# A decoder block in one kernel: attention with its queries in reverse order, a new place for a search, and transposes in halves of the array

## The chip, the cores and the metric

The kernel runs on one core of a Trainium2 chip. Its five engines are TensorE (PE, with PEld for its weight loads), VectorE (DVE), ScalarE (ACT), GpSimd (POOL) and SyncE (SP), which here only issues transfers. The metric is the time of one execution on the device, in microseconds; the less the better.

## The reference

One decoder block over 512 tokens of width 1024, in float32. Cut to what matters here:

```python
h = rms_norm(x, attn_norm)
(a_q, c_k, c_v, s_k, s_v, w_k, w_v, a_g, b_q, b_ckv, i_q, i_k, i_w, g_a, g_b) = split(h @ w_in)
...
# sparse attention: an indexer scores all keys for each query, the best 128 are kept
act = relu(einsum('bthd,bsd->bths', iqb, ik) * idx_scale)
score = where(causal, einsum('bths,bth->bts', act, iwb), NEG)
sel = top_k(score, 128)[1]
s = einsum('bthd,btnd->bthn', qb, k_sel) * scale + tab[rel_bucket(t - sel)]
...
merged = sigmoid(g_a) * (o_a @ w_branch_a) + sigmoid(g_b) * (o_b @ w_branch_b)
x = x + merged @ w_out
# mixture of experts: top 4 of 32, in blocks of 128 rows
hu = xb @ w_gate_up[e] + b_gate_up[e]        # 1024 -> 2048
y = clamped_swiglu(hu) @ w_down[e] + b_down[e]
```

All 16 heads add a bias that depends only on the distance between query and key. Tokens are handled in four tiles of 128.

## The kernel before

Every product in float32 that counts is made of three products of a faster format: ACT copies a weight unit of 1 MB (128 rows of 2048) into `w_hi`, DVE subtracts to get `w_lo` (line 925), and TensorE runs hi·hi, hi·lo and lo·hi (lines 340 to 342). Two `w_hi` and two `w_lo` buffers alternate, so unit u can be split only when unit u-2 is used up.

**Projection.** `project_group` runs over six groups of columns of `w_in`, two units each (`G_CKV`, `G_IQ`, `G_BQ`, `G_AQ`, `G_CS`, `G_W`). Between them stand small jobs that go through two spare PSUM banks in a fixed order, the list `AUX`: TensorE makes one, ACT copies it out (line 690), and the next but one may start. Among them are 16 biases: POOL loads each group of four heads from memory as an overlapped (Hankel) table, one row per query and shifted by one, but its rows come in the wrong direction, and `flip_bias` (line 432) turns the order of its 128 rows over with a product by the flipped identity, in full float32. Eight stand before `G_BQ`, eight behind it.

**Indexer.** Within `G_BQ`, `index_pair` makes 24 score products (three query tiles by eight heads), two at a time on the two halves of the array's rows; ACT applies `relu` (line 735), DVE adds each to the tile's score table (`add_index`, lines 968 and 971). A pair waits for the relu of the pair before, and a relu for the addition four back (`idx_added`). POOL then cuts the causal part of a table (line 328). The search for the best 128 keys takes 16 rounds for each table: a MAX8 (line 931) and a MATCH_REPLACE8 (line 935), 48 rounds in all. `ROUNDS_AT` says how many stand at which place of DVE's program: 36 before attention, the other 12 one by one between the first items of attention. All engines run their instructions in program order.

**Attention.** 104 items (a head and a query tile, or a compressed item for four heads) go through a loop: scores on TensorE, bias and row maximum on DVE (line 1038), exponential on ACT, scaling on DVE (line 1065), transposes on TensorE, values.

**Merge and output.** Ten products; the last, `last_group(t)`, adds its tile to x and feeds the norm, the router and the experts (`turn_tile`, `logits_tile`). It starts when both of its weight units are split.

**Experts.** 32 experts, one block of 128 rows each, in `whole_step`. Step s runs gate and up of expert s (8 units of 12 products, lines 1467 to 1469), adds the bias (`add_bias`, four products on halves of the array's rows), and then runs down of expert s-1 (4 units). Ahead of unit 2 TensorE transposes the activations of the expert before (`act_turn`), ahead of unit 5 the gathered rows of the next (`x_turn`), eight transposes of 128x128 each (line 1472). ACT and DVE split each into hi and lo (lines 1709 and 1935) between the units' own splits (lines 1704 and 1930).

Of the kernel before, what the change touches and what calls it, by code (L numbers as in the profile page):

```python
# [24 lines left out]
F32 = mybir.dt.float32  # L25
# [7 lines left out]
P = 128  # L33
# [35 lines left out]
def pre_moe(nc, io, sb, sem, bank, mem):  # L69
# [31 lines left out]
    hankel = [sb(f"hankel{i}", [P, 4, S], 140 + 8 * i) for i in range(2)]  # L101
# [45 lines left out]
    hankel_loaded = [sem(f"hankel_loaded{i}") for i in range(2)]  # L147
# [62 lines left out]
    def unit_width(u):  # L210
# [3 lines left out]
    AUX = ["vec0", "vec1", "ik", "ckvT", "kv"] + [f"bias{h}" for h in range(2 * NH)] \  # L214
        + ["ck", "cv"] + [f"bqT{c}" for c in range(4)] + [f"aqT{c}" for c in range(4)] \
        + ["hid", "kT0", "kT1", "kcvc", "kT2", "kT3", "kT4", "kcT"]
# [57 lines left out]
    ROUNDS_AT = dict(bq_normed=10, unit8=7, aq_normed=4, unit10=7, unit11=2, windows=0, k_normed=6)  # L274
    EARLY_ROUNDS = sum(ROUNDS_AT.values())
# [25 lines left out]
    def pool(pl):  # L301
# [9 lines left out]
        pl.affine_select(out=row_ok[:], in_=row_ok[:], compare_op=ALU.is_ge, fill=0.0, base=-31,  # L311
                         pattern=[[0, 1]], channel_multiplier=1).then_inc(consts_made, 1)
# [4 lines left out]
        for q in range(4):  # L317
            if q >= 2:
                pl.wait_ge(aux_made, AUX.index(f"bias{4 * q - 5}") + 1)
            src = bass.AP(io["vec_dram"].tensor, 4 * q * 5 * P, [[1, P], [5 * P, 4], [1, S]])  # L320
            pl.dma_start(hankel[q % 2][:], src).then_inc(hankel_loaded[q % 2], 16)
            if q == 1:
                pl.wait_ge(aux_out, AUX.index("ik") + 1)
                pl.dma_start(ikT[HD:P, :], ikT[0:HD, :]).then_inc(ik_copied, 16)
        for qi in range(1, NT):
            pl.wait_ge(idx_added, qi * NH)
            part = score[qi][:, qi * P:(qi + 1) * P]
            pl.affine_select(out=part, in_=part, compare_op=ALU.is_ge, fill=MASKED, base=0,
                             pattern=[[-1, P]], channel_multiplier=1).then_inc(causal_cut, 1)
# [7 lines left out]
    def tensor(te):  # L337
# [104 lines left out]
        project_group(G_IQ)  # L442
        te.wait_ge(normed, NT + 1)
# [10 lines left out]
        flip_bias(range(0, 8))  # L454
        project_group(G_BQ)
        flip_bias(range(8, 16))
# [23 lines left out]

        te.wait_ge(normed, NT + 4)
# [169 lines left out]
        def last_group(t):  # L651
            _, _, c, us = MERGE[9]
            if t == 0:
                te.wait_ge(branch_out, 16)
                te.wait_ge(w_lo_made, us[1] + 1)
            for i, u in enumerate(us):
                for kk in range(4):
                    a = (mT_hi[:, 4 * i + kk, t * P:(t + 1) * P], mT_lo[:, 4 * i + kk, t * P:(t + 1) * P])
                    m = mm3(bank[:, 4 + t, :], a, wt(u, kk, 0, 512), i == 0 and kk == 0, i == 1 and kk == 3)
                if i == 1 or t == 0:  # L660
                    m.then_inc(proj_step, 1)

        last_group(0)
        last_group(1)
        mem["turn_tile"](te, 0)
        last_group(2)
        mem["turn_tile"](te, 1)
        mem["logits_tile"](te, 0)
        last_group(3)


    def scalar(ac):
# [64 lines left out]
        for g in range(NG):  # L737
# [5 lines left out]
            for t in range(NT):  # L743
# [5 lines left out]
                if g == G_CKV:  # L749
# [3 lines left out]
                    ac.activation(iw[:, t, :], b[:, P:P + NH], ACT.Copy, scale=NH ** -0.5).then_inc(proj_out, 1)  # L753
                elif g == G_IQ:
                    ac.activation(iqT[:, t, :], b, ACT.Copy).then_inc(proj_out, 1)
# [6 lines left out]
                else:  # L762
                    ac.activation(k_rows[:, t, 2:4, :], b[:, 0:P].rearrange("p (h d) -> p h d", h=2), ACT.Copy).then_inc(act_step, 1)
                    ac.activation(v_win[:, t, :], b[:, P:2 * P], ACT.Copy).then_inc(act_step, 1)
                    ac.activation(gates[:, t, :], b[:, 2 * P:2 * P + 3 * NH], ACT.Sigmoid).then_inc(proj_out, 1)
# [7 lines left out]
            elif g == G_IQ:  # L773
                aux_copy("ckvT", ckvT[:], aux("ckvT"))
# [3 lines left out]
                for h in range(8):  # L778
                    aux_copy(f"bias{h}", bias[:, h, :], aux(f"bias{h}"))
            elif g == G_BQ:  # L780
                ac.wait_ge(proj_out, 12)
                square_rows(bq_rows[:])
                for h in range(8, 16):
                    aux_copy(f"bias{h}", bias[:, h, :], aux(f"bias{h}"))
# [5 lines left out]
            elif g == G_CS:  # L790
# [3 lines left out]
                for c in range(4):  # L794
                    aux_copy(f"bqT{c}", bqT[:, c, :], aux(f"bqT{c}"))
                for c in range(4):
                    aux_copy(f"aqT{c}", aqT[:, c, :], aux(f"aqT{c}"))
# [15 lines left out]

        copy_kT(0)
# [71 lines left out]
    def o_view(dst, g):  # L886
# [3 lines left out]
                bank[:, 6 + g % 2, 0:2 * P].rearrange("p (h q) -> p h q", h=2))  # L890


    def vector(ve):
# [81 lines left out]

        def rounds(place):
            for r in range(rounds_done[0], rounds_done[0] + ROUNDS_AT[place]):
                top8_of(r)
                take_top8(r)
            rounds_done[0] += ROUNDS_AT[place]  # L980
# [4 lines left out]
        for n in range(16):  # L985
            add_index(n)
        split_unit(6)
        for n in range(16, N_RELU):
            add_index(n)
        split_unit(7)  # L990
# [79 lines left out]
        ve.wait_ge(aux_out, len(AUX))  # L1070
        for n in range(N_ITEMS + 5):
# [60 lines left out]
def moe(nc, io, out, sb, sem, bank, mem):  # L1132
# [114 lines left out]
    ACT_TURN, X_TURN = 2, 5  # L1247
    ACT_ROWS_AT, X_ROWS_AT = ACT_TURN + 3, X_TURN + 3
# [37 lines left out]


# [177 lines left out]
    def tensor(te):  # L1465
# [69 lines left out]

        def x_transpose(e_round, p, event, first=False):
            te.wait_ge(gathered[p], e_round)
            rows_out(event, xg[p], first)

        def gate_up_step(s, p, x_event_end, act_turn=None, x_turn=None, base=None):  # L1540
            te.wait_ge(rowsT_lo, x_event_end)
            for m in range(GU):
# [4 lines left out]
                if m == X_TURN and x_turn is not None:  # L1547
                    x_turn()
# [7 lines left out]
            add_bias(pick[p]).then_inc(hu_made, 1)  # L1556

# [65 lines left out]
        def more_rows_out(n, src, first):  # L1623

            for b in range(2):
                for c in range(4):
                    i = transpose(bank[:, 6 + b, c * P:(c + 1) * P], src[:, (4 * b + c) * P:(4 * b + c + 1) * P])
                i.then_inc(more_rowsT, 1)
# [39 lines left out]
    def scalar(ac):  # L1668
# [37 lines left out]
        def rows_hi(event, dst):  # L1706
            for b in range(2):
                ac.wait_ge(rowsT_made, event + b + 1)
                ac.activation(dst[:, 4 * b:4 * b + 4, :], bank[:, 6 + b, :].rearrange("p (c q) -> p c q", c=4), ACT.Copy)\
                    .then_inc(rowsT_hi, 1)  # L1710
# [27 lines left out]
        rows_hi(0, xT_hi[0])  # L1738
# [4 lines left out]
        rows_hi(2, xT_hi[1])  # L1743
# [14 lines left out]
        def whole_step(s, p, last=False):  # L1758

            for m in range(AHEAD if isinstance(s, int) and s == 1 else 0, 12):  # L1760
                if m == 3 and not (isinstance(s, int) and s == 1):
                    y_rows(s - 2, p, wait=not (isinstance(s, int) and s < 4))
                if m == ACT_ROWS_AT:
                    if isinstance(s, int) and s == 1:
                        ac.wait_ge(base_stored[2], 16)
                    rows_hi(4 * s, aT_hi)
                if m == X_ROWS_AT and not last:
                    rows_hi(4 * s + 2, xT_hi[1 - p])
                split(s, p, m)
            sigmoid(s)  # L1770
# [11 lines left out]
        rows_hi(4 * NE - 2, aT_hi)  # L1782
# [3 lines left out]
        def more_acts(e, column, n):  # L1786
            def rows(first, dst):
                for b in range(2):
                    ac.wait_ge(more_rowsT, 4 * n + (0 if first else 2) + b + 1)
                    ac.activation(dst[:, 4 * b:4 * b + 4, :], bank[:, 6 + b, :].rearrange("p (c q) -> p c q", c=4), ACT.Copy)\  # L1790
                        .then_inc(more_rows_hi, 1)
# [96 lines left out]
    def vector(ve):  # L1888
# [43 lines left out]
        def rows_lo(event, dst, dst_hi):  # L1932
            for b in range(2):
                ve.wait_ge(rowsT_hi, event + b + 1)
                ve.tensor_tensor(dst[:, 4 * b:4 * b + 4, :], bank[:, 6 + b, :].rearrange("p (c q) -> p c q", c=4),  # L1935
                                 dst_hi[:, 4 * b:4 * b + 4, :].bitcast(F32), ALU.subtract).then_inc(rowsT_lo, 1)
# [29 lines left out]
        rows_lo(0, xT_lo[0], xT_hi[0])  # L1966
        for m in range(2, 5):
            split(0, 0, m)
        rows_lo(2, xT_lo[1], xT_hi[1])
# [136 lines left out]
```

## Time and profile before

| what | value |
|---|---|
| time, median of 3 runs | 1786.28 us (1785.56 to 1786.69) |
| the profiled execution | 1782.51 us |
| its span, first to last instruction | 1780.4 us |
| TensorE busy | 1679.6 us (94%) |
| VectorE busy | 1369.5 us (77%) |
| ScalarE busy | 1139.5 us (64%) |
| mean granted TensorE clock | 0.965 |

The profiled execution took 2.1 us more than its span. Busy time of TensorE counts pipelined products that overlap, so its share says only that it is hardly ever without work. By stages: projection to about 210 us, attention to 405, merge and output to 590, routing and the first expert to 650, the loop over experts to the end.

### The profile page before, as it was taken

The numbers are of one execution on the slowest core, as the hardware profiler recorded it, in microseconds if no ns is written. First come the engines' busy times: TensorE is split into PE (matmuls) and PEld (weight loads), VectorE is DVE, ScalarE is ACT, GpSimd is POOL, SyncE is SP. The second block draws the span as 40 slices with busy tenths as digits, with TensorE's granted clock in tenths as the row PEclk, the third lists the DMA queues.
The fourth block names the chain that finished last, engine by engine and source line by source line (L and its number), as shares of the span: only waits on it lengthen the run. The fifth ranks groups of instructions, "written<-read, shape, count | busy, mean of one in ns | idle before, by whom it ended". The sixth has DMA issues, their size and how long they took to land. (4 is left out here: it accounts for less than half of the span.)

```text
span 1780.4 us, 23527 instructions
## 1 busy us (share of the span) xinstructions
PE 1679.6 (94%) x8030; PEld 1326.1 (74%) x8030; DVE 1369.5 (77%) x1441; ACT 1139.5 (64%) x1155; POOL 212.3 (12%) x236
## 2 busy tenths in 40 slices
PE   5999887879998899999999999999999999999995
PEld 4658654448887778888888888888888888888884
DVE  3259676562335769999999999999999999999983
ACT  3443456562223377777777777777777777777773
POOL 0000000000000211111111211121112111211110
PEclk9999889699999799999999999999999999999998
DMA  7411300004225599999999999999999999999990
GB/s 221 133 37 38 118 1 25 1 1 142 95 95 192 194 315 362 377 364 371 373 375 364 366 376 371 371 375 374 367 370 371 378 368 365 377 375 366 365 370 20
DMA packets 107203, 468.11 MB, mean 263 GB/s; under 512 B 17595, under 2 KB 19835, under 8 KB 74380
## 3 DMA queue, kind: packets, MB, share of 16 engines
q1 hardware_dynamic: 93696, 442.54, 65.7%
q0 software_dynamic: 11344, 24.32, 5.3%
q8 instruction: 32, 0.52, 0.1%
q10 hardware_dynamic: 2108, 0.53, 0.1%
q14 instruction: 23, 0.19, 0.0%
HBM read 459.82 MB, written 23.11 MB: 271 GB/s over the span
## 5 line engine op out<-in xcount | busy, mean ns | idle before, releaser
L1930 DVE TENSOR_TENSOR lo<-raw,hi 128x2048 fp32r<-128x2048 f32 x384 | 869.9, 2296 | 91.4 <-ACT hi L1704 89.1
L1704 ACT ACTIVATE hi<-raw 128x2048 fp32r<-128x2048 f32 x384 | 733.1, 1918 | 159.5 <-PE bank L1469 159.5
L1467 PE MATMUL bank<-hi,xT_hi 128*128 128x512 f32 x1024 | 406.6, 397 | 6.0 <-issue 3.4
L1469 PE MATMUL bank<-hi,xT_lo 128*128 128x512 f32 x1024 | 401.1, 392 | 0.0
L1468 PE MATMUL bank<-lo,xT_hi 128*128 128x512 f32 x1024 | 400.4, 391 | 0.0
L1467 PEld LDWEIGHTS bank<-hi,xT_hi 128*128 128x128 f32 x1024 | 193.4, 189 | 44.9 <-issue 3.8
L1469 PEld LDWEIGHTS bank<-hi,xT_lo 128*128 128x128 f32 x1024 | 193.2, 189 | 41.0
L1468 PEld LDWEIGHTS bank<-lo,xT_hi 128*128 128x128 f32 x1024 | 193.7, 189 | 38.4
L1467 PE MATMUL bank<-hi,aT_hi 128*128 128x512 f32 x512 | 203.9, 398 | 2.6 <-DVE aT_lo L1935 2.6
L1469 PE MATMUL bank<-hi,aT_lo 128*128 128x512 f32 x512 | 200.1, 391 | 0.0
L1468 PE MATMUL bank<-lo,aT_hi 128*128 128x512 f32 x512 | 199.9, 390 | 0.0
L925 DVE TENSOR_TENSOR w_lo<-w_raw,w_hi 128x2048 fp32r<-128x2048 f32 (+2 forms) x28 | 59.7, 2131 | 121.8 <-ACT w_hi L704 121.5
L1392 POOL DMA_INDIRECT out<-ybuf,dest_col x32 | 51.1, 1596 | 668.1 <-ACT ybuf L1728 668.1
L1467 PEld LDWEIGHTS bank<-hi,aT_hi 128*128 128x128 f32 x512 | 96.5, 188 | 33.1 <-issue 11.2
L704 ACT ACTIVATE w_hi<-w_raw 128x2048 fp32r<-128x2048 f32 (+2 forms) x28 | 50.0, 1784 | 108.8 <-PE bank L342 108.8
L1469 PEld LDWEIGHTS bank<-hi,aT_lo 128*128 128x128 f32 x512 | 96.4, 188 | 20.7
L1468 PEld LDWEIGHTS bank<-lo,aT_hi 128*128 128x128 f32 x512 | 96.6, 189 | 19.1
L340 PE MATMUL bank<-w_hi,hT_hi 128*128 128x512 f32 (+3 forms) x288 | 105.7, 367 | 0.9 <-DVE oT_lo L1085 0.9
L341 PE MATMUL bank<-w_lo,hT_hi 128*128 128x512 f32 (+3 forms) x288 | 103.3, 359 | 0.0
L342 PE MATMUL bank<-w_hi,hT_lo 128*128 128x512 f32 (+3 forms) x288 | 103.2, 358 | 0.0
L849 ACT ACTIVATE logit<-logit,neg_max 128x512 f32<-128x512 f32 (+3 forms) x96 | 53.9, 561 | 57.6 <-DVE neg_max L1038 57.5
L346 PE MATMUL bank<-ident,logit 128*128 128x128 f32 (+4 forms) x272 | 57.3, 320 | 35.4 <-DVE logit L1065 14.7
(281 smaller groups left out, 2003.1 us busy)
## 6 DMA issues: line engine op xcount, KB each, us to landing
raw<-w_gate_up SPq DMA_DIRECT2D x256, 1024.0 KB, 7.9
raw<-w_down SPq DMA_DIRECT2D x128, 1024.0 KB, 7.5
w_raw<-w_in SPq DMA_DIRECT2D x16, 1024.0 KB, 5.1
hankel<-vec_dram POOLq DMA_DIRECT2D x4, 1024.0 KB, 6.2
w_raw<-w_out SPq DMA_DIRECT2D x4, 1024.0 KB, 5.0
x_in<-x SPq DMA_DIRECT2D x4, 512.0 KB, 6.8
x<-x SPq DMA_DIRECT2D x1, 2048.0 KB, 7.8
w_raw<-w_branch_a SPq DMA_DIRECT2D x2, 1024.0 KB, 5.9
```

The source lines that it names most:

```text
L340: te.matmul(out, a[0], b[0], start=first, stop=False)
L341: te.matmul(out, a[0], b[1], start=False, stop=False)
L342: return te.matmul(out, a[1], b[0], start=False, stop=last)
L346: return te.matmul(out, a, ident[0:n, 0:n], is_transpose=True, start=True, stop=True)
L849: ac.activation(v, v, ACT.Exp, bias=neg_max[:, c:c + 1], scale=-1.0, accum_out=row_sum[:, c:c + 1]).then_inc(exp_made, 1)
L925: ve.tensor_tensor(w_lo[u % 2][:, :, 0:n], w_raw[u % 3][:, :, 0:n], w_hi[u % 2][:, :, 0:n].bitcast(F32), ALU.subtract).then_inc(w_lo_made, 1)
L1392: pl.indirect_dma_start(out_rows, bass.IndirectOffsetOnAxis(dest_col[p][:], 0), ybuf[p][:], None, bounds_check=S - 1, oob_is_err=False, co ...
L1467: te.matmul(out, a[0], b[0], start=first, stop=False)
L1468: te.matmul(out, a[0], b[1], start=False, stop=False)
L1469: return te.matmul(out, a[1], b[0], start=False, stop=last)
L1704: ac.activation(hi[k][:], raw[slot(s, p, m, RAW)][:], ACT.Copy).then_inc(unit_hi, 1)
L1930: ve.tensor_tensor(lo[k][:], raw[slot(s, p, m, RAW)][:], hi[k][:].bitcast(F32), ALU.subtract).then_inc(unit_lo, 1)
```

## The change

1. **Queries in reverse order.** Within each tile, the queries of both mixers and of the indexer are laid out backward (ACT and DVE read or write their copies with a negative step). The bias table then has the right direction as it comes from memory: POOL loads it straight into `bias`, and the 16 flips on TensorE and their 16 copies on ACT are gone. `iw` and the branch gates, which have the queries on the partitions, are turned over instead: one small product each (`turn_over`, 32 and 96 columns), with a copy by ACT. The copy of an output head reads backward again, so all that follows is in order. The causal cut and `row_ok` are mirrored. The third and fourth load of biases now wait for weight units 5 and 6 to be copied (`w_hi_made`).
2. **The search.** Ten of the sixteen rounds of the first table stand between additions of the other two: one behind addition 11, one behind 15, one behind each from 16 to 23. The other places take 34 in place of 36, so 44 rounds stand before attention, 4 in it.
3. **The last product** is taken in halves: tiles 0 and 1 with the first unit, then both with the second, then tile 2's first half, and only then the first `turn_tile`.
4. **x transposes.** The rows of an expert are transposed as 16 products of 64 rows by 128 columns, two at a time on the two halves of the array, with one bank each; and `x_turn` moves from ahead of unit 5 to behind `add_bias`. The copies of ACT and DVE for it move behind the split of unit 11.

```diff
-    ROUNDS_AT = dict(bq_normed=10, unit8=7, aq_normed=4, unit10=7, unit11=2, windows=0, k_normed=6)
-    EARLY_ROUNDS = sum(ROUNDS_AT.values())
+    ROUND_BEHIND = (11, 15) + tuple(range(16, 24))
+    ROUNDS_AT = dict(bq_normed=5, unit8=8, aq_normed=4, unit10=8, unit11=3, windows=0, k_normed=6)
+    EARLY_ROUNDS = len(ROUND_BEHIND) + sum(ROUNDS_AT.values())
...
-                pl.wait_ge(aux_made, AUX.index(f"bias{4 * q - 5}") + 1)
+                pl.wait_ge(w_hi_made, q + 4)
...
-            pl.dma_start(hankel[q % 2][:], src).then_inc(hankel_loaded[q % 2], 16)
+            pl.dma_start(bias[:, 4 * q:4 * q + 4, :], src).then_inc(bias_loaded, 16)
...
-        def flip_bias(heads):
-            for h in heads:
-                dst = aux_begin(f"bias{h}")
-                te.wait_ge(hankel_loaded[(h // 4) % 2], 16 * (h // 8 + 1))
-                te.matmul(dst, flip[:], hankel[(h // 4) % 2][:, h % 4, :], start=True, stop=True).then_inc(aux_made, 1)
+        def turn_over(name, rows):
+            m = te.matmul(aux_begin(name)[:, 0:rows.shape[-1]], flip[:], rows, start=True, stop=True)
+            m.then_inc(aux_made, 1)
...
-                    ac.activation(iqT[:, t, :], b, ACT.Copy).then_inc(proj_out, 1)
+                    ac.activation(backward(iqT[:, t, :])[0], backward(b)[1], ACT.Copy).then_inc(proj_out, 1)
...
-        last_group(0)
-        last_group(1)
+        for t, i in ((0, 0), (1, 0), (0, 1), (1, 1), (2, 0)):
+            last_group(t, i)
         mem["turn_tile"](te, 0)
-        last_group(2)
+        last_group(2, 1)
         mem["turn_tile"](te, 1)
         mem["logits_tile"](te, 0)
-        last_group(3)
+        last_group(3, 0)
+        last_group(3, 1)
...
         for n in range(16):
             add_index(n)
+            if n in ROUND_BEHIND:
+                next_round()
         split_unit(6)
         for n in range(16, N_RELU):
             add_index(n)
+            if n in ROUND_BEHIND:
+                next_round()
         split_unit(7)
...
+        def transpose_half(dst, src, c, half):
+            r = slice(half * HD, half * HD + HD)
+            return te.matmul(dst, src[r, c * P:(c + 1) * P], ident[r, r], is_transpose=True, start=True, stop=True)
+
+        def x_out(src, event):
+            for c in range(8):
+                for b in range(2):
+                    m = transpose_half(bank[:, 6 + b, c * HD:(c + 1) * HD], src, c, b)
+                    if c == 7:
+                        m.then_inc(event, 1)
+
         def x_transpose(e_round, p, event, first=False):
             te.wait_ge(gathered[p], e_round)
-            rows_out(event, xg[p], first)
+            if not first:
+                te.wait_ge(rowsT_lo, event)
+            te.nop(nofuse=True)
+            x_out(xg[p], rowsT_made)
...
-                if m == X_TURN and x_turn is not None:
-                    x_turn()
...
             add_bias(pick[p]).then_inc(hu_made, 1)
+            if x_turn is not None:
+                x_turn()
...
-                if m == X_ROWS_AT and not last:
-                    rows_lo(4 * s + 2, xT_lo[1 - p], xT_hi[1 - p])
                 split(s, p, m)
-            swiglu(s, p, between=11)
+            split(s, p, 11)
+            if not last:
+                rows_lo(4 * s + 2, xT_lo[1 - p], xT_hi[1 - p], True)
+            swiglu(s, p)
```

## Rows read from the trace of the kernel before

**Rows 1.** Busy time by stretch: us, each engine's busy time (instructions), granted clock, DMA share, GB/s.
```profile
135.00:180.00 45.00, 42.58 (x253) 37.67 (x252) 42.91 (x86) 17.24 (x28) 4.16 (x8) 0.96 0.17 49
...
210.30:243.80 33.50, 24.06 (x118) 15.05 (x120) 31.40 (x86) 14.01 (x31) 0.00 (x0) 0.68 0.00 1
243.80:260.00 16.20, 14.28 (x99) 8.66 (x96) 11.17 (x37) 9.98 (x24) 0.00 (x0) 0.92 0.00 1
...
1216.40:1251.70 35.30, 35.30 (x165) 28.87 (x164) 32.40 (x20) 27.57 (x19) 5.74 (x6) 1.00 1.00 372
```

**Rows 2.** Timeline of PE around the flips: start, us, what, count, [idle before].
```profile
70.97 7.48 PE L432 MATMUL bank<-hankel,flip 128*128 128x512 f32 x16
...
112.95 1.88 PE L432 MATMUL bank<-hankel,flip 128*128 128x512 f32 x4
117.88 5.61 PE L432 MATMUL bank<-hankel,flip 128*128 128x512 f32 x12 [3.05 <-ACT bias L690]
122.92 0.80 PE L340 MATMUL bank<-w_hi,hT_hi 128*128 128x512 f32 x1
```

**Rows 3.** Timeline of DVE from the additions to the start of attention.
```profile
92.53 1.34 DVE L971 SCALAR_TENSOR_TENSOR score<-idx_act,iw,score 128x384 f32<-128x384 f32 x2 [1.28 <-ACT idx_act L735]
...
112.19 1.61 DVE L971 SCALAR_TENSOR_TENSOR score<-idx_act,iw,score 128x512 f32<-128x512 f32 x2 [2.41 <-ACT idx_act L735]
...
129.20 0.42 DVE L931 MAX8 top<-score 128x8 f32<-128x256 f32 x1
...
130.17 0.43 DVE L931 MAX8 top<-score 128x8 f32<-128x256 f32 x1
...
177.22 3.80 DVE L1009 TENSOR_TENSOR windows<-cT,pe 128x496 f32<-128x496 f32 x4
191.18 1.49 DVE L1016 TENSOR_REDUCE stat<-k_square 128x20 f32<-128x1280 f32 x1 [10.16 <-ACT k_square L801]
...
200.69 0.69 DVE L931 MAX8 top<-score 128x8 f32<-128x512 f32 x1
...
202.21 0.69 DVE L931 MAX8 top<-score 128x8 f32<-128x512 f32 x1
```

**Rows 4.** Timeline of ACT: the copy of weight unit 6, within `G_BQ`.
```profile
97.62 1.92 ACT L704 ACTIVATE w_hi<-w_raw 128x2048 fp32r<-128x2048 f32 x1
```

**Rows 5.** Timeline of DVE: items 12 and 18 of attention.
```profile
245.20 0.68 DVE L1038 CUSTOM_DVE_ANT_0 logit<-bank,bias 128x512 f32<-128x512 f32 x1
...
258.03 0.30 DVE L1033 TENSOR_TENSOR logit<-bank,bias 128x92 f32<-128x92 f32 x1 [1.62 <-PE bank L518]
```

**Rows 6.** Timeline at the last product: the first unit's split on DVE, then PE.
```profile
550.64 2.29 DVE L925 TENSOR_TENSOR w_lo<-w_raw,w_hi 128x2048 fp32r<-128x2048 f32 x1 [7.81 <-ACT w_hi L704]
...
563.95 0.76 PE L340 MATMUL bank<-w_hi,mT_hi 128*128 128x512 f32 x1 [4.48 <-DVE w_lo L925]
...
567.05 0.39 PE L341 MATMUL bank<-w_lo,mT_hi 128*128 128x512 f32 x1
```

**Rows 7.** Timeline of PE: small float32 products, an x turn, a bias.
```profile
188.77 3.46 PE L471 MATMUL bank<-windows,w 128*128 128x62 f32 x30
...
1233.44 1.03 PE L1472 MATMUL bank<-ident,xg 128*128 128x128 f32 x8
...
1242.58 0.73 PE L1532 MATMUL bank<-b_parts,pick 64*128 64x512 f32 x4
```

**Rows 8.** Weight loads by line: count, ns min/median/max, first and last start, shapes.
```profile
L1472 PEld LDWEIGHTS bank<-ident,xg x256: 137/139/231, 614.9 to 1693.7; 128*128 128x128 f32 x128
...
L346 PEld LDWEIGHTS bank<-ident,k_rows x20: 108/109/111, 196.5 to 208.6; 128*64 128x64 f32 x20
```

**Rows 9.** Timeline of DVE and of ACT in a step: next step's splits, the output's copy.
```profile
1249.92 6.69 DVE L1930 TENSOR_TENSOR lo<-raw,hi 128x2048 fp32r<-128x2048 f32 x3
...
1254.55 1.12 ACT L1728 ACTIVATE ybuf<-bank,gate_col 128x1024 f32<-128x1024 f32 x1 [0.88 <-PE bank L1469]
```

**Rows 10.** Waits of SP's queue from 1100 to 1700 us: total, times, longest.
```profile
SPq L1293 <- DVE lo L1930: 468.3, 204, 4.6
```

More of the change, by code:

```diff
@@ L100, in pre_moe @@
     bias = sb("bias", [P, 2 * NH, S], 108)
-    hankel = [sb(f"hankel{i}", [P, 4, S], 140 + 8 * i) for i in range(2)]
+    iw_rows = sb("iw_rows", [P, NT, NH], 17.53125)
+    gate_rows = sb("branch_gate_rows", [P, NT, NH * 3], 18.25)
     attn_gain = sb("attn_gain", [P, D], 156)
@@ L146, in pre_moe @@
     tab_masked, vec_stored = sem("tab_masked"), sem("vec_stored")
-    hankel_loaded = [sem(f"hankel_loaded{i}") for i in range(2)]
+    bias_loaded = sem("bias_loaded")
     ik_copied, w1_loaded, c_copied = sem("ik_copied"), sem("w1_loaded"), sem("c_copied")
@@ L211, in unit_width, with backward @@
         return max(dst + src.shape[-1] for dst, src in units[u])
-    AUX = ["vec0", "vec1", "ik", "ckvT", "kv"] + [f"bias{h}" for h in range(2 * NH)] \
-        + ["ck", "cv"] + [f"bqT{c}" for c in range(4)] + [f"aqT{c}" for c in range(4)] \
-        + ["hid", "kT0", "kT1", "kcvc", "kT2", "kT3", "kT4", "kcT"]
+    AUX = ["vec0", "vec1", "ik", "iw", "ckvT", "kv", "ck", "cv"] + [f"bqT{c}" for c in range(4)] + [f"aqT{c}" for c in range(4)] \
+        + ["hid", "gates", "kT0", "kT1", "kcvc", "kT2", "kT3", "kT4", "kcT"]
+    def backward(columns):
+        blocks = columns.rearrange("p (n q) -> p n q", n=NT)
+        return blocks, blocks[:, :, ::-1]
     def aux(name):
@@ L442, in tensor @@
         project_group(G_IQ)
+        te.wait_ge(proj_out, 4)
+        turn_over("iw", iw_rows[:].rearrange("p t h -> p (t h)"))
         te.wait_ge(normed, NT + 1)
@@ L479, in transpose_k @@
             m.then_inc(aux_made, 1)
+        te.wait_ge(proj_out, 4 * NG)
+        turn_over("gates", gate_rows[:].rearrange("p t g -> p (t g)"))
         te.wait_ge(normed, NT + 4)
@@ L974, in vector, with next_round @@
         rounds_done = [0]
+        def next_round():
+            top8_of(rounds_done[0])
+            take_top8(rounds_done[0])
+            rounds_done[0] += 1
         def rounds(place):
[L977 to L980, printed above, removed]
+            for _ in range(ROUNDS_AT[place]):
+                next_round()
         split_unit(4)
@@ L1623, in more_rows_out @@
         def more_rows_out(n, src, first):
[L1625 to L1628, printed above, removed]
+            if first:
+                te.nop(nofuse=True)
+                x_out(src, more_rowsT)
+            else:
+                for b in range(2):
+                    for c in range(4):
+                        i = transpose(bank[:, 6 + b, c * P:(c + 1) * P], src[:, (4 * b + c) * P:(4 * b + c + 1) * P])
+                    i.then_inc(more_rowsT, 1)
             te.wait_ge(more_rows_lo, 4 * n + (2 if first else 4))
@@ L1789, in rows @@
                     ac.wait_ge(more_rowsT, 4 * n + (0 if first else 2) + b + 1)
-                    ac.activation(dst[:, 4 * b:4 * b + 4, :], bank[:, 6 + b, :].rearrange("p (c q) -> p c q", c=4), ACT.Copy)\
-                        .then_inc(more_rows_hi, 1)
+                    ac.activation(*turned(dst, b, first), ACT.Copy).then_inc(more_rows_hi, 1)
             def splits(first, last):
@@ L1980, in whole_step @@
                         ve.wait_ge(base_stored[3], 16)
-                    rows_lo(4 * s, aT_lo, aT_hi)
-                if m == X_ROWS_AT and not last:
-                    rows_lo(4 * s + 2, xT_lo[1 - p], xT_hi[1 - p])
+                    rows_lo(4 * s, aT_lo, aT_hi, False)
                 split(s, p, m)
-            swiglu(s, p, between=11)
+            split(s, p, 11)
+            if not last:
+                rows_lo(4 * s + 2, xT_lo[1 - p], xT_hi[1 - p], True)
+            swiglu(s, p)
         whole_step(1, 1)
@@ L2002, in rows @@
                     ve.wait_ge(more_rows_hi, 4 * n + (0 if first else 2) + b + 1)
[L2003 to L2004 removed]
+                    low, both = turned(dst, b, first)
+                    ve.tensor_tensor(low, both, turned(dst_hi, b, first)[0].bitcast(F32), ALU.subtract).then_inc(more_rows_lo, 1)
             def splits(first, last):
```

85 lines of the change are left out of this document (42 added, 43 removed).

## The prediction

> **What bounds the kernel now.** I read the busy time by stretch first, then each engine's timeline where two stand close. In the projection TensorE is busy almost throughout, yet from 135 to 180 us DVE is at 42.9 of 45 us too [rows 1]: there is no third of it to give away. At the start of attention DVE has 31.4 of 33.5 us and TensorE runs at a mean clock of 0.68, so it isn't what ends last; DVE is. Sixteen us later DVE is at 11.2 of 16.2 and TensorE at 14.3 of 16.2 [rows 1]. In the loop over experts, where 30 of 32 steps run, TensorE is busy for all of a step's 35.3 us at full clock, DVE for 32.4, ACT for 27.6 [rows 1]. A product of 512 columns takes 0.227 us there: 35.3 less two turns of 0.88 and about 0.9 for the bias, over 144. So I count TensorE's time in the projection and the loop, DVE's at the start of attention, and look in each place for the engine that is late next.
>
> **Term 1, projection: 11 us less.** The flips hold TensorE from 70.97 for about 7.3 us (7.48 less the overlap of the last) and from 112.95 to 122.92, 9.97 us, of which 3.05 are a wait for ACT's bias copies [rows 2]: 17.3 us go. The two `turn_over` products have 32 and 96 columns against 512 of a flip, which takes 7.48/8 = 0.94 us: 0.1 and 0.2 us at most. ACT's 16 copies go as well; ACT has the room (17 of 45 us) [rows 1]. Bias loads land long before attention.
>
> What is late next is DVE, in four places.
> (a) The first moved round needs the causal cut of table 1. POOL makes it, but stands first at its fourth bias load, which now waits for ACT's copy of unit 6. That copy ends at 99.54 [rows 4], 7.2 earlier now: 92.3; with the issue of the load and the cut itself some 93.6. DVE is done with addition 11 at 93.87 - 7.2 = 86.7 [rows 3], and stands 7 us with additions 12 to 15 queued behind the round. Relu 16 waits for addition 12, relu 17 for 13, and TensorE's pair 9 for relu 17: I get pair 9 1.3 us late, and `G_BQ` ends at 107.5, against 105.75 with no stall: 1.7 lost.
> (b) A round of table 1 takes 0.97 us (129.20 to 130.17) [rows 3]. Eight of them between the last additions put the end of addition 23 and its round at 114.2; before, the additions ended at 113.8 [rows 3], 7.2 us later against TensorE than now. Split 7 and the norm of the b queries are four passes over 2048 columns, about 2.2 us each as a split [rows 6], and 1.4 us of small steps: 124.4. Five rounds end at 129.3, split 8 at 131.5. TensorE, through `G_AQ` (96 products, 22 us), wants it at 129.6: 1.9 lost.
> (c) Eight rounds (table 2's 1.25 us, between 0.97 and table 3's 1.52 = 202.21 - 200.69 [rows 3]) and split 9 end at 143.6, wanted at 142.6: 1.0 lost.
> (d) Norm of the a queries, four rounds, split 10, eight rounds, split 11: 169.9, wanted at 169.8. Three rounds more and the windows (3.80 us [rows 3]) end at 178.3; TensorE's first product on them could start at 176.1: 2.2 late, of which the wait for the k norm took 0.8 anyway: 1.4 lost.
> 17.3 - 0.3 - 1.7 - 1.9 - 1.0 - 0.1 - 1.4 = 10.9, call it 11. The 10.16 us in which DVE stood before the k norm [rows 3] are what pays for the ten rounds. Bounds: 7 (1 us more at each stall, for a clock that drops there as it did behind the wait in rows 6) to 15 (no stall but the windows').
>
> **Term 2, attention: 5 us less.** The first 12 items had a round each: 33.5/12 = 2.79 us an item [rows 1]. Without rounds, items 12 to 18 take (258.03 - 245.20)/6 = 2.14 us, group change included [rows 5]. Eight items lose a round: 8 x 0.65 = 5.2. Bounds: 3, if TensorE's clock stays low, to 8 x 1.52 = 12.2, if DVE alone counts.
>
> **Term 3, last product: 6 us less.** TensorE stands 4.48 us for the split of the second unit and then runs seven products in 3.10 us instead of 1.6 [rows 6]: 4.5 and some 1.4. The first unit is split at 552.93 [rows 6]. Two tiles' first halves are 24 products, 5.4 us, more than the 4.5. Tile 0 is complete at about 567.6, its norm at 572.8 (5 us, as before), and five halves keep TensorE going until 573.05. So 5.8 us; bounds 4.5, if the norms and not TensorE set the end, and 6.
>
> **Term 4, the loop: 13 us less.** An x turn is eight transposes at a pitch of (1.03 - 0.27)/7 = 0.11 us, 0.88 in all [rows 7], and nothing hides it. The new one is 16 half products. The trace shows none, so I bound it. A transpose of float32 streams its 128 columns in 0.11 us; 64 columns should stream in 0.055. The weight load: with 128 columns it lasts 140 ns, with 64 it lasts 109 [rows 8], so 31 ns per 64 columns, 62 per 128, and the rest is latency. Two halves at once: the four bias products, 64 rows each, fit in 0.73 us [rows 7], where one has 512 columns and 0.44 to 0.50 us; so two by two they run side by side. Eight pairs at 0.055 to 0.062 make 0.44 to 0.5 us. Behind the bias, TensorE is in this form already, so no new change of form is paid. Gain 0.43 a step, 30 steps: 12.9. Bounds: 0 a step (load bound, or one at a time at 0.055) and 0.5 a step, 15.
>
> Is DVE in time? In a step, the splits of the next begin at 1249.92 and the first ends 2.2 us later, at 1252.1; TensorE starts on it at about 1254.3, as its last down product ends (ACT's copy, released by it, starts at 1254.55) [rows 9]. The x rows (1.3 us) now stand ahead of that, and TensorE comes 0.4 later: 1252.1 + 1.3 against 1254.7, 1.3 us to spare. ACT's x copies (1.0 us) delay the sigmoid and DVE's gate by as much, within that. The gather of the next rows lands some 20 us ahead. SP only waits for free buffers, 468 of 600 us [rows 10], so transfers are ahead.
>
> The Trainium skill, "TensorE: Matmul & The Clock Gate", section "LDWEIGHTS (loading the stationary operand)", speaks against this term: it gives P / 1.2 ns for P columns, whatever the number of rows. That is 107 ns for 128 columns; the windows' products in rows 7 agree with it (0.110 us apart), the transposes' loads in rows 8 do not, and by it an x turn would stay at 8 x 0.107 = 0.86 us. Rows 8 say 62 for a transpose.
>
> **Sum.** 10.9 + 5.2 + 5.8 + 12.9 = 34.8. From the profiled execution's 1782.5 (span 1780.4 plus 2.1 around it): 1747.7. The median of the runs is 3.8 above the profiled one, so the forecast is 1751.5.
>
> **Rivals.**
> R1, the load sets the pace. The 62-column products come at (3.46 - 0.27)/29 = 0.110 us though they stream for less, so there the load of 128 columns is the pace [rows 7]. If it is so for half transposes (or if they run singly at 0.055), the turn stays at 0.88, term 4 is 0: 1764.4. Against it: those loads aren't transposes, and rows 8. 0.17. It is also what the rule of the Trainium skill's page "TensorE: Matmul & The Clock Gate" would make of it.
> R2, transfers become the bound: 372 GB/s in a step with DMA at a share of 1.00 [rows 1]. Then the loop keeps its 35.35 us: 1764.4 again. Against it: rows 10. 0.05.
> R3, DVE is later than I count. Ten more rounds' worth of program order in a stretch in which it was at 95%; if terms 1 and 2 give 6 and 3: 1758.6. 0.12.
> R4, more: DVE alone sets attention (12.2) and term 1 gives 13: 1742.5. 0.08.
> R5, the other side: the halves run one after the other, each with a load of 0.11. 16 x 0.11 = 1.76 a turn, 0.88 more a step, 26.4 in all, against 21.9 of the other terms: 1790.8. It decides from 0.73 us more a step on. Against it are the bias products, side by side. 0.03.
>
> **Chances.** Forecast 0.55, with a range of its own of 1746 to 1757. Range 1742 to 1766, which holds all but R5 and a part of R4: about 0.9 by this count. A change below 0.2% (3.6 us) can't be told from none. Faster 0.96, same 0.01, slower 0.03.
>
> **What would show it.** Right: no L432; TensorE's L340 of `G_AQ` begins near 107.5; DVE stands about 7 us before the first MAX8, near 93.6; short waits of TensorE for w_lo at units 8 and 9; attention's first scores near 199; no wait of 4.5 us at the last product; x turns of about 0.45 us behind each bias; a step of 34.9 us. Wrong: an x turn of 0.8 us or more; TensorE waiting for `lo` or `glu` in the loop; L1930's first split of a step released after TensorE is free; POOL's cut later than 94; TensorE's clock falling in `G_AQ`.

## The result and the profile after

| | before | after |
|---|---|---|
| median of the runs | 1786.49 us (1785.56 to 1790.32, 4 runs) | 1767.44 us (1765.51 to 1768.28, 4 runs) |
| profiled execution, span | 1782.5, 1780.4 us | 1768.3, 1766.1 us |
| mean granted TensorE clock | 0.965 | 0.955 |

The ratio is 0.9888 (95% interval 0.9871 to 0.9905): faster by 19.0 us in the medians and by 14.3 in the two profiled executions, where 34.8 were forecast. I cut both traces at three instructions of TensorE: the first product of attention, the first of the merge behind it, and the first of the routing behind the last product.

| stretch | before | after | difference | forecast |
|---|---|---|---|---|
| start to attention (term 1) | 210.29 | 214.17 | +3.9 | -10.9 |
| attention (term 2) | 190.20 | 187.64 | -2.6 | -5.2 |
| merge to routing (term 3) | 200.91 | 196.93 | -4.0 | -5.8 |
| routing and experts (term 4) | 1179.00 | 1167.36 | -11.6 | -12.9 |

So it is term 1, 15 us off. The stretches of after, with the same columns as [rows 1]:

```profile
135.00:180.00 45.00, 38.27 (x269) 35.06 (x267) 42.93 (x78) 15.18 (x37) 4.16 (x8) 1.00 0.44 137
...
175.00:180.00 5.00, 3.14 (x26) 2.94 (x24) 4.78 (x6) 3.20 (x12) 0.00 (x0) 1.00 1.05 387
180.00:185.00 5.00, 5.00 (x31) 5.00 (x31) 4.61 (x6) 2.33 (x3) 0.00 (x0) 0.64 0.29 106
185.00:190.00 5.00, 5.00 (x26) 5.00 (x25) 4.79 (x10) 0.00 (x0) 0.00 (x0) 0.50 0.00 0
...
1218.00:1252.95 34.95, 34.95 (x174) 28.73 (x173) 32.53 (x20) 27.58 (x20) 5.69 (x6) 1.00 0.96 368
```

Up to 180 us the kernel does what was forecast, but about 2 us late. `G_AQ` begins at 109.47 us, where 107.5 was forecast:

```profile
70.73 1.13 PE L459 MATMUL bank<-w_ukv,ckvT 128*128 128x128 f32 x8 [2.54 <-ACT ckvT L698]
...
73.00 0.63 PE L347 MATMUL bank<-w_lo,hT_hi 128*128 128x512 f32 x1
...
109.47 0.40 PE L346 MATMUL bank<-w_hi,hT_hi 128*128 128x512 f32 x1
```

Behind the stand of 2.54 us, which the kernel before has too (2.62), the granted clock is 0.57 from 72 to 76 us (1.00 before). It falls there in five of the thirteen profiles without flips (after, e3, e7, e9, e10). The waits of TensorE from 60 to 200 us (instruction, what it waited for; total, times, longest):

```profile
PE bank L346 <- DVE w_lo L931: 3.3, 3, 1.4
...
PE bank L476 <- issue: 1.9, 1, 1.9
PE bank L400 <- ACT idx_act L743: 1.6, 1, 1.6
```

The pair behind relu 17 waits 1.6 (forecast 1.7 lost), the units' splits 3.3 (1.38 and 0.66 at units 8 and 9, 1.28 at 11; forecast 1.9, 1.0, 0.1), the windows 1.9 (1.4). The first moved round on DVE stands behind the cut, as forecast, but the cut ends at 95.80 us, not 93.6, and "later than 94" was a sign of being wrong:

```profile
95.84 0.43 DVE L937 MAX8 top<-score 128x8 f32<-128x256 f32 x1 [7.05 <-POOL score L334]
```

Then the clock. TensorE's timeline where the windows are ready:

```profile
179.48 12.16 PE L476 MATMUL bank<-windows,w 128*128 128x62 f32 x64 [1.86 <-issue]
191.43 0.69 PE L436 MATMUL bank<-branch_gate_rows,flip 128*128 128x96 f32 x2
192.34 0.40 PE L352 MATMUL bank<-ident,k_rows 128*64 128x128 f32 x1 [0.22 <-ACT hidT L810]
192.66 0.69 PE L359 MATMUL bank<-ident,k_rows 128*64 128x128 f32 x2
...
214.17 1.06 PE L525 MATMUL bank<-kcT,aqT 64*128 64x31 f32 x4 [0.31 <-ACT kcT L698]
```

These products begin 9.3 us earlier than before, where they began at 188.77 [rows 7]. But before they took 7.26 us and now 12.16:

```profile
188.77 7.26 PE L471 MATMUL bank<-windows,w 128*128 128x62 f32 x64
196.55 0.30 PE L346 MATMUL bank<-ident,k_rows 128*64 128x128 f32 x1 [0.52 <-DVE k_rows L1020]
...
210.29 0.98 PE L518 MATMUL bank<-kcT,aqT 64*128 64x31 f32 x5 [0.31 <-ACT kcT L690]
```

The 64 products take 4.9 us more, and from the first k transpose to attention it is 21.83 us instead of 13.74, 8.1 more: 13.0 us given back, at a granted clock of 0.50 from 182 us on, the lower of the two levels (1.2 GHz). The idle in front is listed as 1.86 us of issue; VectorE's windows, at 175.62 to 179.4 in its timeline, are what ended it.

The last product in halves has no wait of 4.5 us. It ends 5.4 us earlier (the last tile's last product at 585.18 against 590.61), and then the clock falls in the last logits:

```profile
589.55 1.09 PE L1876 MATMUL bank<-ident,h 128*128 128x128 f32 x8 [1.40 <-DVE h L1857]
590.48 6.42 PE L1887 MATMUL bank<-w_router_sb,h2T 128*128 128x32 f32 x32
598.74 0.76 PE L1504 MATMUL bank<-chosen,tri 128*128 128x128 f32 x2 [1.84 <-DVE chosen L1911]
```

Before, with the same stand of 1.40 us ahead of them, they were done at full clock:

```profile
594.98 1.09 PE L1838 MATMUL bank<-ident,h 128*128 128x128 f32 x8 [1.40 <-DVE h L1819]
595.91 3.66 PE L1849 MATMUL bank<-w_router_sb,h2T 128*128 128x32 f32 x32
601.40 0.76 PE L1484 MATMUL bank<-chosen,tri 128*128 128x128 f32 x2 [1.84 <-DVE chosen L1873]
```

The loop, at bias and x turn of after:

```profile
1266.90 0.39 PE L1489 MATMUL bank<-hi,xT_lo 128*128 128x512 f32 x1
1267.22 0.73 PE L1552 MATMUL bank<-b_parts,pick 64*128 64x512 f32 x4
1267.79 0.66 PE L1559 MATMUL bank<-ident,xg 64*128 64x64 f32 x16
1268.38 0.50 PE L1487 MATMUL bank<-hi,aT_hi 128*128 128x512 f32 x1
1268.71 0.39 PE L1488 MATMUL bank<-lo,aT_hi 128*128 128x512 f32 x1
```

From the product ahead to the second behind it is 1.81 us; less two pitches of 0.227, bias and turn hold TensorE for 1.36. The bias alone did so for 0.86 before (1242.27 to 1243.58), so the turn costs 0.50 instead of 0.88, and the step is 34.95 us instead of 35.3.

### The profile page after: what moved, and what is told of

It is laid out like the page before. It is cut to its first block and busy times, and to the rows that moved or that the text cites. A ratio compares the mean times of both kernels' runs of the same rounds, so it can differ in the third digit from the quotient of the medians.

```text
span 1766.1 us, 23950 instructions
## 1 busy us (share of the span) xinstructions
PE 1670.2 (95%) x8258; PEld 1325.7 (75%) x8258; DVE 1371.3 (78%) x1441; ACT 1130.6 (64%) x1141; POOL 215.8 (12%) x236
## 5 line engine op out<-in xcount | busy, mean ns | idle before, releaser
L1412 POOL DMA_INDIRECT out<-ybuf,dest_col x32 | 70.9, 2216 | 650.3 <-ACT ybuf L1767 650.3
```

The source lines that it names most:

```text
L1412: pl.indirect_dma_start(out_rows, bass.IndirectOffsetOnAxis(dest_col[p][:], 0), ybuf[p][:], None, bounds_check=S - 1, oob_is_err=False, co ...
```

## The experiments

The theory: a stand of 1.9 us of TensorE is not worth 1.9 us. It lets the clock fall, and the small products behind it, which kept full clock before, do not bring it back. The rival: small products at that place lose the clock whatever stands ahead of them. Each kernel was compared with the kernel before on the same chip; its medians there were 1786.7 us for e1 to e4, 1786.6 for e5 to e8 and 1787.4 for e9 to e12. These are three chips, so a difference between two groups carries their difference too.

| | median us (range) | ratio to before (95% interval) |
|---|---|---|
| e1 | 1755.46 (1754.20 to 1756.68) | 0.9829 (0.9800 to 0.9858) |
| e2 | 1751.40 (1749.17 to 1753.69) | 0.9800 (0.9769 to 0.9831) |
| e3 | 1756.95 (1752.93 to 1761.26) | 0.9843 (0.9812 to 0.9874) |
| e4 | 1776.11 (1773.79 to 1778.67) | 0.9937 (0.9914 to 0.9960) |
| e5 | 1763.37 (1762.07 to 1767.26) | 0.9880 (0.9855 to 0.9906) |
| e6 | 1764.46 (1759.69 to 1766.50) | 0.9877 (0.9850 to 0.9904) |
| e7 | 1760.07 (1755.16 to 1763.92) | 0.9848 (0.9822 to 0.9875) |
| e8 | 1749.05 (1746.04 to 1753.20) | 0.9795 (0.9766 to 0.9823) |
| e9 | 1755.17 (1753.12 to 1758.35) | 0.9823 (0.9793 to 0.9853) |
| e10 | 1746.09 (1743.55 to 1748.71) | 0.9762 (0.9731 to 0.9794) |
| e11 | 1743.04 (1741.99 to 1745.14) | 0.9752 (0.9723 to 0.9781) |
| e12 | 1774.00 (1770.63 to 1779.55) | 0.9930 (0.9909 to 0.9950) |

**e1, the windows first.**
```diff
-    ROUNDS_AT = dict(bq_normed=5, unit8=8, aq_normed=4, unit10=8, unit11=3, windows=0, k_normed=6)
+    ROUNDS_AT = dict(bq_normed=5, unit8=8, aq_normed=4, unit10=8, unit11=0, windows=0, k_normed=9)
```


> The changed kernel with the three rounds behind split 11 moved behind the norm of the k rows (unit11=0, k_normed=9), so the windows are made about 4.5 us earlier and TensorE does not stand 1.86 us before its products on them. Theory (the granted clock fell to half at 181.7 us because TensorE had just stood twice, 1.28 us at 170 and 1.86 us at 177.6): the 64 products on the windows take 7.3 us instead of 12.2 and the transposes of k run at full clock, attention starts near 199 instead of 214.2, and the whole is 10 to 14 us shorter than the changed kernel's 1767.4: 1754 to 1757. Rival (the clock falls at that place whatever stands before it, because the products there are small): only the stand of 1.9 us goes, 1765.5. Second rival: the one stand of 1.28 us that is left still lets it fall, same 1765.5.

12.0 us less than the changed kernel. The products on the windows begin at 174.8 and take 7.25 us, and attention starts at 202.3, not 199: the nine rounds now delay VectorE's share of the compressed keys, TensorE stands 4.0 us for a copy of k between 190 and 200, and behind that the clock falls all the same (0.50 from 195 to 200 us).

**e2, the stand filled.** Nothing but TensorE's program changes, and nothing that it computes is used.
```diff
-        te.wait_ge(windows_made, 4)
         dst = aux_begin("hid")
+        te.wait_ge(bias_loaded, 64)
+        for h in range(2):
+            te.matmul(dst, flip[:], bias[:, h, :], start=True, stop=True)
+        te.wait_ge(windows_made, 4)
```


> The changed kernel with two extra float32 products of 512 columns (0.94 us each) into the bank of the windows' products, ahead of the wait for the windows; VectorE's program is untouched, their results are overwritten. TensorE then has work in the 1.86 us in which it stood. Theory (the stand makes the clock fall): the products on the windows start at the same time, at full clock, and attention starts 13 us earlier: 1754 to 1757. Rival (small products make it fall, or the time since an earlier fall): no change, 1767 to 1768.

16.0 us less, the theory's number or a little more. Stretches and timeline of e2:

```profile
180.00:185.00 5.00, 5.00 (x47) 5.00 (x47) 4.61 (x6) 2.16 (x3) 0.00 (x0) 1.00 0.43 158
185.00:190.00 5.00, 4.55 (x31) 3.13 (x31) 4.76 (x12) 0.83 (x4) 0.00 (x0) 1.00 0.01 3
```
```profile
179.27 7.36 PE L479 MATMUL bank<-windows,w 128*128 128x62 f32 x64
187.32 0.27 PE L352 MATMUL bank<-ident,k_rows 128*64 128x128 f32 x1 [0.45 <-ACT gates L701]
...
201.03 0.98 PE L528 MATMUL bank<-kcT,aqT 64*128 64x31 f32 x5 [0.31 <-ACT kcT L701]
```

The same products start at the same time (179.27 against 179.48) and run at full clock, and attention comes 13.1 us earlier. VectorE is as late as in the changed kernel. So the small products alone do not lose the clock: without the stand they keep it, and the rival is out. e4, the other kernel that keeps the stand, has the fall again (0.50 from 181 us on), and the profiles of the other eleven of these kernels, the stand filled or absent, do not. Nor is it the stand of 1.28 us at unit 11, eight us earlier, which is 0.34 in e2: e4 has none there and loses the clock, e7 and e10 have one of 1.02 us and keep it.

**e3, the search where it was**: 36 rounds early, 12 in attention.
```diff
-    ROUND_BEHIND = (11, 15) + tuple(range(16, 24))
-    ROUNDS_AT = dict(bq_normed=5, unit8=8, aq_normed=4, unit10=8, unit11=3, windows=0, k_normed=6)
+    ROUND_BEHIND = ()
+    ROUNDS_AT = dict(bq_normed=10, unit8=7, aq_normed=4, unit10=7, unit11=2, windows=0, k_normed=6)
```

> The changed kernel with the search as in the kernel before (36 rounds ahead of attention at the old places, none between additions, 12 in attention). VectorE has 8 rounds less ahead of the windows and is never late, so TensorE's waits for w_lo (3.3 us) and for the windows (1.9 us) go. Theory (stands make the clock fall): full clock up to attention, which starts some 18 us earlier, near 196, and is 5 us longer for its 8 more rounds: about 1755. Rival (the clock falls there anyhow): 5 us won before attention, 5 lost in it: 1767.

1757.0, near the theory's 1755. The traces reach the merge at 388.0 (e3), 389.3 (e1) and 388.4 us (e2), which looks as if the moved rounds gave back ahead of attention (197.3 against 201.0) what they save in it (190.8 us in e3, 187.4 in e2). But e3's profile is ahead of e2's by 3.2 us before the first round stands anywhere (the product on `ckvT` starts at 68.90 against 72.07), and only some 2 us of that go again, where the clock falls at 71 us in e3 and not in e2. It is also the fastest of e3's executions, and e2's the slowest of its own: in the medians e3 is 5.5 us behind e2, with intervals that overlap. So what the moved rounds are worth with the clock kept stays open.

**e4 and e7, the last product as before**, on the changed kernel and on e2.
```diff
-        for t, i in ((0, 0), (1, 0), (0, 1), (1, 1), (2, 0)):
-            last_group(t, i)
+        last_group(0)
+        last_group(1)
         mem["turn_tile"](te, 0)
-        last_group(2, 1)
+        last_group(2)
...
-        last_group(3, 0)
-        last_group(3, 1)
+        last_group(3)
```

> The changed kernel with the last product in the order of the kernel before: the wait of 4.5 us and the slow products behind it are back. Forecast's term 3: 5.8 us slower, 1773.2. Theory from the trace after (the halves end the last product 5.4 us earlier, but the clock then falls at 591 instead of 599 and the last logits take 6.4 us instead of 3.7, so the first product of the routing is only 2.7 us earlier): 2.7 us slower, 1770.1, with the last logits at full clock again.

> The kernel of e2 with the last product in the order of the kernel before: term 3 priced with the clock up to attention in order. Forecast's term: 5.8 us more, 1757.2. From e4 (8.7 us slower than the changed kernel in the median) the price may be higher, because the last logits then run at half clock in either order: 7 to 8, 1759.

Both are 8.7 us slower than their twins, more than either expectation. The last logits run at half clock in this order too (e7):

```profile
585.36 1.20 PE L1878 MATMUL bank<-ident,h 128*128 128x128 f32 x8 [1.40 <-DVE h L1859]
586.35 6.87 PE L1889 MATMUL bank<-w_router_sb,h2T 128*128 128x32 f32 x32
```

So my reading that the halves made them slow was wrong: the profiled execution of before was a lucky one, the only one of the four with the old order that has them at full clock. From merge to routing the old order took 200.9 (before), 202.3 (e12), 204.2 (e4) and 205.1 us (e7), 203.1 in the mean; the new one 196.9 to 197.0 in the kernel after and e1 to e3.

**e5, the x turn as before**, on e2; the copies of ACT and DVE return to their old places too.
```diff
+                if m == X_TURN and x_turn is not None:
+                    x_turn()
...
             add_bias(pick[p]).then_inc(hu_made, 1)
-            if x_turn is not None:
-                x_turn()
...
-            x_out(xg[p], rowsT_made)
+            rows_out(event, xg[p], first)
```

> The kernel of e2 (the stand before the windows filled) with the whole x turn as in the kernel before: eight transposes of 128x128 ahead of unit 5. This prices term 4 alone. Forecast: 12.9 us more than e2's 1751.4, 1764.3, a step of 35.35 us instead of 34.95. From the traces so far (from the first expert product to the end: 1160.9 us before, 1148.1 in e2) 12 to 13 us. Rival (the loop's gain came from elsewhere, such as less contention for transfers): less than 8.

12.0 us more, a step of 35.35 us. From the routing to the end 1179.7 us, against 1166.2 in e2.

**e6, the halves at the old place**, on e2, with the copies of ACT and DVE moved back as well.
```diff
+                if m == X_TURN and x_turn is not None:
+                    x_turn()
...
             add_bias(pick[p]).then_inc(hu_made, 1)
-            if x_turn is not None:
-                x_turn()
```

> The kernel of e2 with the x turn still in 16 halves, but back ahead of unit 5, between full products, instead of behind the bias. Forecast's reason for the place (behind the bias TensorE is in this form already, no change of form is paid): each step costs one change there and back more, some 0.2 to 0.45 us, so 6 to 13 us in 30 steps: 1757 to 1765; at 0.43 nothing is left of the halves' gain. Rival (the place is worth nothing, the halves everything): 1751.4, within 1 us.

13.1 us more than e2, as much as e5: all of the gain is gone. TensorE at the turn in e6:

```profile
1250.61 0.39 PE L1492 MATMUL bank<-hi,xT_lo 128*128 128x512 f32 x1
1250.92 0.71 PE L1562 MATMUL bank<-ident,xg 64*128 64x64 f32 x16
1251.57 0.50 PE L1490 MATMUL bank<-hi,xT_hi 128*128 128x512 f32 x1
1251.90 0.40 PE L1491 MATMUL bank<-lo,xT_hi 128*128 128x512 f32 x1
```

1.29 us from product to second product, less 0.454: the turn costs 0.84, against 0.50 behind the bias and 0.88 in eight whole transposes. So I put 0.34 us down to changing the array's form and back. The Trainium skill says in "TensorEngine Tiling (Array Packing)", section "Key Properties", that changing the tiling mode drains the engine; the trace agrees, and this is what it costs here.

**e8, the last stands filled**, on e2.
```diff
         mem["logits_tile"](te, 1)
+        te.wait_ge(h2T_out, 4)
+        for _ in range(6):
+            te.matmul(bank[:, 2, 0:P], ident[:], ident[:], start=True, stop=True)
         mem["turn_tile"](te, 3)
```
and eight more ahead of the wait for `chosen_made`.

> The kernel of e2 with six float32 products of 128 columns (about 0.23 us each) ahead of the last tile's transposes, where TensorE stands 1.40 us for the norm, and eight ahead of the routing, where it stands 1.84 us for VectorE; their results are overwritten. Theory (these stands make the clock fall for the last logits, 6.88 us instead of 3.66): 3.2 us less, and up to 3 more where the tables and the first expert's products run at full clock: 1745.5 to 1748.5. Rival (the small products of this stretch make it fall whatever stands): 1751.4, or up to 1 us more where a filling product is late.

2.4 us less in the medians, within the spread of either and less than the 3.2 expected, 3.0 in the profiles. Of e8:

```profile
574.06 4.18 PE L1895 MATMUL bank<-w_router_sb,h2T 128*128 128x32 f32 x32
```

The last logits take 4.18 us where e2 took 6.88: most of the fall is put off, not all, and it comes right behind them (the clock is 0.50 from 578 us on).

**e9, forty rounds**, on e8.
```diff
-    ROUNDS_AT = dict(bq_normed=5, unit8=8, aq_normed=4, unit10=8, unit11=3, windows=0, k_normed=6)
+    ROUNDS_AT = dict(bq_normed=4, unit8=7, aq_normed=4, unit10=7, unit11=1, windows=0, k_normed=7)
```

> The kernel of e8 with 40 rounds ahead of attention instead of 44: one less behind the norm of the b queries, behind unit 8 and behind unit 10, one instead of three behind unit 11, seven instead of six behind the k norm. TensorE's waits for w_lo (2.3 us in e8) and the filled stand before the windows (1.9 us) should go and attention, with 8 rounds in it instead of 4, take 1.5 to 2 us more. If lateness of VectorE is worth its waits: 1.5 to 2.5 us less than e8's 1749.05, 1747. Rival (what is won ahead of attention is given back in it, as e3 beside e2: 388.0 against 388.4 us at the merge): 1749.

A miss: 6.1 us more in the medians, 2.5 in the profiles. TensorE's waits for w_lo went (2.3 to 0.4 us), yet attention started only 0.9 us earlier (197.85) and lasted 3.7 longer (191.2 against 187.5), as long as with 12 rounds in it (e3 and e12, 190.8 and 190.7). Part of what the waits gave was lost ahead: in e9's profile the clock is at 0.50 from 72 to 74 us, and in e8's it is at 1.00. Whether its four more rounds in attention cost the rest, or where the clock happened to fall there, I have not found out; a single profile doesn't tell them apart (below).

**e10 and e11, attention filled**, on e8.
```diff
+            for _ in range({0: 14, 1: 7}.get(n, 0)):
+                te.matmul(pT_bank(n)[:, 0:P], ident[:], ident[:], start=True, stop=True)
             te.wait_ge(p_scaled, n + 1)
```
In e11 the 0 is a 1.

> The kernel of e8 with extra float32 products of 128 columns, 14 ahead of the first and 7 ahead of the second item's transposes in attention, where TensorE stands 3.6 and 1.7 us for VectorE. In e8 the clock is at half from about 205 to 215 us. Theory (stands make it fall): full clock there, and 1 to 3 us less, where VectorE does not set the pace: 1746.5 to 1748. Rival (VectorE sets the pace of the first items, so the clock is worth nothing there): 1749.

> The kernel of e10 with one more extra product (0.23 us at full clock) ahead of each other item's transposes in attention. In e8 TensorE runs at half clock from 314 to 336 us and for parts of 250 to 310 us; it is busy 85 to 90 per cent. If more work in its gaps keeps the clock up: up to 10 us less, 1737 to 1745. Rival (the extra products lie in the way more than the clock gives back; 102 of them are 23 us of work, of which perhaps half falls into gaps): 5 to 12 us more, 1752 to 1759.

e10 is 3.0 us below e8, e11 another 3.1 below that, with 102 products more in it. Each step alone is within the intervals; e11's slowest execution (1745.1) is below e2's fastest (1749.2). Stretch 310 to 340 us, e8 first, then e11:

```profile
310.00:340.00 30.00, 26.39 (x104) 12.67 (x102) 15.60 (x78) 13.99 (x54) 0.00 (x0) 0.59 0.00 0
```
```profile
310.00:340.00 30.00, 27.97 (x180) 17.35 (x179) 20.40 (x95) 18.93 (x67) 0.00 (x0) 1.00 0.00 1
```

TensorE has 180 instructions where it had 104; 44 of them are the added products, two to each, and the rest belong to items that stand elsewhere in e8. Attention lasts 180.7 us (e8 187.5, e10 185.5), at a mean granted clock of 0.98 (e8 0.84). e11 is the fastest kernel of the study, 1743.0 us: 24.4 below the changed kernel, 16.0 of it by one pair of products ahead of the windows.

**e12, reversed queries alone**, on the kernel before: all of the diff of part 1 ahead of the prediction, and nothing of parts 2 to 4. Its core:
```diff
-            pl.dma_start(hankel[q % 2][:], src).then_inc(hankel_loaded[q % 2], 16)
+            pl.dma_start(bias[:, 4 * q:4 * q + 4, :], src).then_inc(bias_loaded, 16)
...
-        flip_bias(range(0, 8))
         project_group(G_BQ)
-        flip_bias(range(8, 16))
         project_group(G_AQ)
```

> The kernel before with the first part of the change alone: queries in reverse order, no flips, no copies of biases; search, last product and x turn as before. Forecast's first terms give 17.3 less 0.3 for the turned products, and nothing lost to VectorE: 17 us less, 1769.5. From the trace of e3 (first product on the windows at 175.6 us instead of 188.8, attention's first at 197.3 instead of 210.3): 13 us less, 1773.5. Rival (the clock falls in attention instead and takes part of it back): 8 to 11 less, 1776 to 1778.

13.4 us less. The products on the windows begin at 176.8 (188.8 before), attention at 198.5. TensorE now waits 2.8 us for the split of unit 8, with the search at its old places; the kernel before has no such wait.

## Why the prediction was wrong

The forecast was 1751.5 us (1742 to 1766), the result 1767.4, 1.4 us above the range.

- **Term 1 is the step that failed**, at its point (d): "2.2 late, of which the wait for the k norm took 0.8 anyway: 1.4 lost". The size of the stand was right (1.9 us), as were (a), (b) and (c): 1.7, 1.9 and 1.0 forecast, 1.6, 1.38 and 0.66 measured; with unit 11 and the windows the waits make 6.8 us, against 6.1. (The wait for the k norm that (d) sets off is listed as 0.5 before, not 0.8.) But the stand was priced at its own length. Behind it the small products up to attention, 21 us of them at full clock, ran at half clock, 13.0 us more, and e2 gets 13.1 back with VectorE as late as ever. The same omission shows at a smaller size ahead of `G_BQ`: some 2 us for the fall at 72 us. My lower bound of 7 allowed 1 us of clock at each stall, taken from a place where full products of 512 columns follow and the clock returns in 3.1 us [rows 6]. What follows the windows is of another kind. And "TensorE's clock falling in `G_AQ`" stood among the signs, for the wrong stretch.
- The flips alone, 17.3 us of TensorE's time, gave 13.4 (e12), 12.0 up to the windows. 2.8 of the rest is the wait for unit 8: VectorE is late there without a single moved round.
- **Term 2**, 5.2 forecast. By item 18, whose bias now begins at 257.84 instead of 258.03 [rows 5], the changed kernel had won back the 3.9 us of its late start, so 4.1; by the merge 2.6 were left. With the clock kept, 187.4 (e2) against 190.8 (e3): 3.4. But the same 4 rounds gave 184.1 (e5) to 189.9 us (e7), so a single profile doesn't settle this term; the mean of the eight profiles with 4 rounds is 187.4, that of the three with 12 (before, e3, e12) 190.6, which makes 3.2.
- **Term 3**, 5.8 forecast, 4.0 in the two profiles, 6.2 in the mean of those with either order, 7.3 and 8.1 in the pairs with the last logits at half clock in both (e4, e7), 8.7 in the medians. The mechanism and the 5.4 us at its end are right; what follows depends on where the clock falls.
- **Term 4**, 12.9 forecast: 11.6 in the profiles, 12.0 in the medians (e5). R1, the load as the pace, is out: the turn costs 0.50. The section on LDWEIGHTS of the Trainium skill's page "TensorE: Matmul & The Clock Gate" would leave it at 0.86, an estimate from its rule; here the measurement decides against it. That behind the bias no change of form is paid was worth the whole term (e6).
- R2 is out: 377 GB/s in a step of 34.95 us in e2, above the 372 of before [rows 1]. R3 named the right stretch and a time, 1758.6, for more lateness; it was not lateness but the clock.

e2 lands at 1751.4, on the forecast, but not term by term: in profiles it is 28.8 below before (9.3, 2.8, 3.9 and 12.8), and the other 6 us are spread of the executions: the one profiled of before was 4.0 us below its median, that of e2 2.3 above its own.

## What to carry to other kernels

Price a stand of TensorE by what comes behind it: before wide products it cost its length and a little here, before many small ones it can cost them their clock, and a few products of no use in the gap were then the cheapest repair. When a change makes an engine late, look at which stretch the new wait opens, not only at how long it is. Pieces of an array in another form pay when they stand beside others of that form; alone they pay for the change of form what they save.

## What the hardware showed that I had not expected

- The same 64 products of 62 columns and the k transposes behind them ran at full clock in e2 and before, and at half in the kernel after, where the clock did not return in the 36 us from 182 to 218. They hold a clock that they do not win back. Not all small products are so: in the kernel before the clock is 0.50 to 0.53 from 171 to 174 us, behind a stand of 2.13 us, and 1.00 from 175 on, with nothing but 128x128 transposes of the queries in between:

```profile
169.83 1.06 PE L346 MATMUL bank<-ident,bq_rows 128*128 128x128 f32 x8 [2.13 <-ACT craw_k L690]
171.14 1.97 PE L346 MATMUL bank<-ident,bq_rows 128*128 128x128 f32 x8 [0.25 <-ACT bqT L690]
173.03 3.10 PE L346 MATMUL bank<-ident,aq_rows 128*128 128x128 f32 x16
```

- A stand of about 2 us can let the clock fall and need not: behind that same stand it falls in eleven of the fourteen profiles and keeps 1.00 in three (after, e7, e10).
- Products whose results nobody uses shorten the kernel by 8 us more in attention, the last logits and the routing (e2 to e11), though TensorE was 81 to 82% busy there (e2, after).
- The same instructions take different times, by where the clock falls: attention with four rounds 184.1 to 189.9 us in eight profiles (after, e1, e2, e4 to e8). The product on `ckvT` starts between 68.90 (e3) and 72.07 us (e2), with nothing ahead of it that these kernels do differently. A difference below 3 us in one stretch of two profiles proves little here.
